# Token tiles 64 bytes further on in the turned stages, and another order of their products in three of them

### What is the reference?

```python
def swiglu(x, w_gate_up, w_down):
    gate, up = jnp.split(x @ w_gate_up, 2, axis=-1)      # (256, 1024) @ (1024, 5632)
    return (jax.nn.silu(gate) * up) @ w_down

def _conv_ffn(h, w_up, conv_w, w_down):
    u = h @ w_up                                         # (256, 1024) @ (1024, 5632)
    ...
    return (jax.nn.silu(a) * b) @ w_down
```

### What does the change do?

The tile of tokens becomes 128 bytes longer for each partition. The short convolution, the gated delta rule and the mixer keep their tokens at its start (`xhl`); the five up-projections write and read theirs 64 bytes further on (`far`). All that lies behind the tile in the on-chip memory moves by 128 bytes. Beside that the order of the products within a column block changes in three of the turned stages: in `ffn10` wide and narrow are taken in turn, chunk by chunk; in `ffn11` and `ffn2` each second column block takes its low parts first, except in a group's first tile. The number and the sizes of the products stay.

```diff
--- before.py
+++ after.py
@@ -234,8 +234,16 @@
 
         low = [at(f"low{i}", [P, ROWS * GW], raw_at + i * ROWS * GW * 4, F32R) for i in range(RAWS)]
         high = [sb(f"high{i}", [P, ROWS * GW], F32R) for i in range(HIGHS)]
-        xhl = sb("xhl", [P, DC, 2, SEQ], F32R)
+        tokens = sb("xhl", [P, DC * 2 * SEQ + 32], F32R)
+
+        def tokens_from(o):
+            return tokens[:, o:o + DC * 2 * SEQ].rearrange("p (c two t) -> p c two t", c=DC, two=2)
+        xhl, far = tokens_from(0), tokens_from(16)
         xh, xl = xhl[:, :, 0, :], xhl[:, :, 1, :]
+
+        def halves(s):
+            x = far if s.far else xhl
+            return x[:, :, 0, :], x[:, :, 1, :]
         slab_at = nc.sbuf_base
         slab = sb("slab", [P, 2 * FC * SEQ])
 
@@ -518,16 +526,31 @@
                     if i == 0 and c == 2 and second_pair is not None:
                         second_pair()
                     o = two[c // 2][:, c % 2, :]
-                    for kk in range(kn):
+                    def from_high(kk, start, stop=False):
                         cols = slice(kk * GW + c * P, kk * GW + (c + 1) * P)
                         if whole:
-                            nc.tensor.matmul(o, high[t % HIGHS][:, cols], xhl[:, k0 + kk, :, :].rearrange("p two t -> p (two t)"), start=(k0 + kk == 0), stop=False)
-                        else:
-                            nc.tensor.matmul(o[:, 0:SEQ], high[t % HIGHS][:, cols], xh[:, k0 + kk, :], start=(k0 + kk == 0), stop=False)
-                            nc.tensor.matmul(o[:, 0:SEQ], high[t % HIGHS][:, cols], xl[:, k0 + kk, :], start=False, stop=False)
-                    for kk in range(kn):
+                            return nc.tensor.matmul(o, high[t % HIGHS][:, cols], far[:, k0 + kk, :, :].rearrange("p two t -> p (two t)"), start=start, stop=stop)
+                        nc.tensor.matmul(o[:, 0:SEQ], high[t % HIGHS][:, cols], far[:, k0 + kk, 0, :], start=start, stop=False)
+                        return nc.tensor.matmul(o[:, 0:SEQ], high[t % HIGHS][:, cols], far[:, k0 + kk, 1, :], start=False, stop=stop)
+
+                    def from_low(kk, stop):
                         cols = slice(kk * GW + c * P, kk * GW + (c + 1) * P)
-                        mm = nc.tensor.matmul(o[:, 0:SEQ], low[t % RAWS][:, cols], xh[:, k0 + kk, :], start=False, stop=(k0 + kk == k - 1))
+                        return nc.tensor.matmul(o[:, 0:SEQ], low[t % RAWS][:, cols], far[:, k0 + kk, 0, :], start=False, stop=stop)
+                    last = k0 + kn == k
+                    if groups[gi][0] == "ffn10_up":
+                        for kk in range(kn):
+                            from_high(kk, k0 + kk == 0)
+                            mm = from_low(kk, last and kk == kn - 1)
+                    elif groups[gi][0] in ("ffn11_up", "ffn2_up") and c % 2 and k0:
+                        for kk in range(kn):
+                            from_low(kk, False)
+                        for kk in range(kn):
+                            mm = from_high(kk, False, last and kk == kn - 1)
+                    else:
+                        for kk in range(kn):
+                            from_high(kk, k0 + kk == 0)
+                        for kk in range(kn):
+                            mm = from_low(kk, last and kk == kn - 1)
                     if k0 + kn == k and c % 2:
                         mm.then_inc(acc_ready[c // 2], 1)
                     elif c == 3:
@@ -541,7 +564,7 @@
                 for i, t in enumerate(ts):
                     if tb == 0 and i == len(ts) - 1:
                         turn_x(pe, s, 1, 0)
-                    tile_products(pe, t, tb, xh, xl, before)
+                    tile_products(pe, t, tb, *halves(s), before)
                 if tb == 0:
                     turn_x(pe, s, 1, 1)
 
@@ -595,6 +618,7 @@
             mm.then_inc(tr_ready, 1)
 
         def x_high(act, s, tb, hs=range(2)):
+            xh, _ = halves(s)
             for h in hs:
                 u = s.norm_unit + 2 * tb + h
                 act.wait_ge(tr_ready, u + 1)
@@ -604,6 +628,7 @@
                                          scale=s.g0(ch)).then_inc(xh_ready, 1)
 
         def x_low(dve, s, tb, hs=range(2)):
+            xh, xl = halves(s)
             for h in hs:
                 u = s.norm_unit + 2 * tb + h
                 dve.wait_ge(xh_ready, 16 * s.n + 4 * (2 * tb + h) + 4)
@@ -800,6 +825,7 @@
         class TurnedUp:
+            far = True
...
         class ShortConv:
+            far = False
...
         class GatedDelta:
+            far = False
...
         class Mixer:
+            far = False
```

### What does the profiler show before the change?

The page is one execution under the profiler, slowest core; times in us unless marked ns, Lnnn a source line. Parts: engine busy times, 40 slices in busy tenths (PEclk is TensorE's granted clock), DMA queues, the critical chain, the costliest instruction groups (busy, mean ns, idle before and its releaser), DMA issues.

```text
span 1607.3 us, 27808 instructions
## 1 busy us (share of the span) xinstructions
PE 1590.6 (99%) x11143; PEld 1348.8 (84%) x11143; DVE 1046.0 (65%) x1600; ACT 906.1 (56%) x1383; POOL 268.8 (17%) x233
## 2 busy tenths in 40 slices
PE   9999999999999999999999999999999999999999
PEld 7888888888888888887777888888887787799997
DVE  6665576766556664588766566655657855869873
ACT  6565455655546654596555456554557632566652
POOL 2221001122101220024031001220040200014320
PEclk9999999999999999999999999999999999999999
DMA  8665565666556666553222347666453312556552
GB/s 281 191 190 186 188 202 177 190 185 193 189 180 206 187 190 192 186 158 96 89 80 93 105 144 224 191 190 196 145 174 118 93 29 93 163 178 184 184 184 92
DMA packets 209250, 261.90 MB, mean 163 GB/s; under 512 B 21803, under 2 KB 145122, under 8 KB 209122
## 3 DMA queue, kind: packets, MB, share of 16 engines
q1 hardware_dynamic: 208834, 259.60, 51.7%
q10 hardware_dynamic: 288, 0.52, 0.1%
HBM read 259.01 MB, written 1.05 MB: 162 GB/s over the span
## 4 chain that ended last, share of the span: by engine, by line
PE 91%; DVE 5%; ACT 2%; issue 1%; DMA 0%; SPq 0%; POOL 0%; DVEq 0%; ACTq 0%
PE acc L491 14%; PE acc L493 13%; PE acc L492 13%; PE acc L524 9%; PE acc L530 6%; PE aux L524 5%; PE tr L524 5%; PE tr L530 3%; PE aux L530 3%; DVE low L464 1%; PE acc L527 1%; PE acc L526 1%; PE aux L491 1%; ACT high L454 1%; PE aux L493 1%
## 5 line engine op out<-in xcount | busy, mean ns | idle before, releaser
L464 DVE TENSOR_TENSOR low<-raw,high 128x1024 fp32r<-128x1024 f32 (+1 forms) x488 | 591.7, 1224 | 346.3 <-ACT high L454 345.5
L454 ACT ACTIVATE high<-raw 128x1024 fp32r<-128x1024 f32 (+1 forms) x488 | 507.8, 1049 | 336.4 <-PE acc L493 170.6
L524 PE MATMUL acc<-xhl,high 128*128 128x512 f32 x640 | 201.3, 396 | 0.0
L491 PE MATMUL acc<-high,xhl 128*128 128x512 f32 (+2 forms) x464 | 190.4, 410 | 1.3 <-DVE low L464 0.5
L491 PE MATMUL acc<-high,hh 128*128 128x512 f32 x472 | 184.9, 392 | 0.0
L493 PE MATMUL acc<-high,hl 128*128 128x512 f32 x472 | 183.8, 389 | 0.0
L492 PE MATMUL acc<-low,hh 128*128 128x512 f32 x472 | 183.7, 389 | 0.0
L493 PE MATMUL acc<-high,xhl 128*128 128x512 f32 (+2 forms) x464 | 178.7, 385 | 0.0
L492 PE MATMUL acc<-low,xhl 128*128 128x512 f32 (+2 forms) x464 | 177.9, 383 | 0.0
L530 PEld LDWEIGHTS acc<-xhl,low 128*128 128x128 f32 x800 | 145.2, 189 | 28.3
L530 PE MATMUL acc<-xhl,low 128*128 128x256 f32 x800 | 158.0, 279 | 0.0
(11 more groups left out here) (526 smaller groups left out, 2734.1 us busy)
## 6 DMA issues: line engine op xcount, KB each, us to landing
raw<-in_ffn_w_gate_up SPq DMA_DIRECT2D x350, 256.0 KB, 3.1
raw<-in_ffn_w_down SPq DMA_DIRECT2D x176, 256.0 KB, 3.0
raw<-in_gdn_w_in SPq DMA_DIRECT2D x96, 256.0 KB, 3.0
raw<-in_ffn_up SPq DMA_DIRECT2D x88, 256.0 KB, 3.1
raw<-in_w_in SPq DMA_DIRECT2D x72, 256.0 KB, 2.9
raw<-in_sc_w_in SPq DMA_DIRECT2D x48, 256.0 KB, 3.1
raw<-in_ffn_down SPq DMA_DIRECT2D x44, 256.0 KB, 2.9
raw<-in_gdn_w_out SPq DMA_DIRECT2D x32, 256.0 KB, 2.9
```

The source lines that it names most:

```text
L454: nc.scalar.activation(high[t % HIGHS][:, 0:n], raw[t % RAWS][:, 0:n], ACT.Copy).then_inc(high_ready, 1)
L464: nc.vector.tensor_tensor(low[t % RAWS][:, 0:n], raw[t % RAWS][:, 0:n], high[t % HIGHS][:, 0:n].bitcast(F32), ALU.subtract).then_inc(low_r ...
L491: nc.tensor.matmul(o, a, wh, start=(k0 + kk == 0), stop=False)
L524: nc.tensor.matmul(o, high[t % HIGHS][:, cols], xhl[:, k0 + kk, :, :].rearrange("p two t -> p (two t)"), start=(k0 + kk == 0), stop=False)
```

### What were the times without the change?

| | before |
|---|---|
| time, median of 3 runs (lowest to highest) | 1609.94 us (1608.79 to 1609.98) |
| span of the profiled execution | 1607.3 us |
| TensorE matmul (PE) busy | 1590.6 us, 99% |
| weight load of TensorE (PEld) busy | 1348.8 us, 84% |
| VectorE (DVE), ScalarE (ACT) busy | 1046.0 us, 906.1 us |
| granted TensorE clock, in tenths of full speed | 9 in all 40 slices |
| share of PE in the chain of work that ended last | 91% |
| wide products of the turned stages | x1280 (L524, on acc, aux and tr) |
| narrow products with the low part | x1600 (L530, 320 of them in ffn2) |

### What happened to the run time?

Change in run time: +0.4%.

The changed kernel takes 1615.42 us (median of 3 runs, 1614.92 to 1616.36), against 1609.94 us before: a ratio of 1.004, with a 95% interval of 1.0027 to 1.0054. It is slower by 5.5 us: little, but clear of the scatter of the runs. The span of the profiled execution went from 1607.3 to 1613.2 us, the granted clock is still 9 in all 40 slices, and PE is still busy for 99% of the span and 92% of the chain that ended last. So it is TensorE's own pace that changed, and it is read stage by stage.

The account below looks back on a forecast made before the run. TensorE, busy for 99% of the span, was taken as the bound, so only the distance between starts could shrink: 4 ns on each of 640 blocks, 2.6 us, giving about 1607.3 us. Predicted: 1607.0 us, range 1600 to 1612 us.

Parts of the forecast that it names:

- the two sides of the sum: Turned products: addresses disturbing less could gain 7 to 10 us more; shifted rows or size switches could make about 1616 us.
- a yardstick for a pure stream of wide products: Where TensorE does nothing but wide products, it starts one every 0.2265 us (4.53 us for 20).
- The 13 ns or so that a product seemed to cost beyond its columns: Every product, either size: about 13 ns, same whether tokens flow or are loaded, so the shift was expected not to touch it.
- an effect of addresses: Turned products: if loads and flowing tokens disturbed each other by address, 2 or 3 ns off each of 3520, 7 to 10 us.
- 4 ns a block: Turned stages with two wide and two narrow products: mixing sizes costs about 4 ns on each of 640 blocks, 2.6 us.
- nothing in `ffn2`: ffn2's 160 blocks hold one size only, so a new order has nothing to remove there.
- The switch of sizes: ffn10: switching size after every product, or the shifted rows, might cost some 2 ns per turned product; chance of slower 0.16.
- the forecast's 1616 us for the slow side: Strongest way to slower: shifted rows or ffn10's size switches cost some 2 ns per turned product, about 1616 us; slower 0.16.

### Why was the prediction wrong?

The main cause of the slowdown lies outside the stages that the change was aimed at. The token tile grew by 128 bytes, so the hidden tiles behind it (`hh` and `hl`, which TensorE loads in the down-projections) moved by 128 bytes against the streamed weights, and the 1401 products measured that load them became 6 ns slower on average (227.0 to 232.95 ns): 8.4 us. With those 128 bytes alone the kernel took 1618.09 us against 1609.01 us; with the whole change but the hidden tiles laid ahead of the tokens, where their distance from the weights differs from the old one by a multiple of 4096 bytes, it took 1606.4 us; and with 128 bytes ahead of everything, so that no distance changed, 1608.7 us against 1608.96 us.

In what follows a turned stage is one in which a block of the weight is loaded and the tokens flow past it, 512 columns in a wide product and 256 in a narrow one; a block is two wide and two narrow products, in `ffn2` six narrow ones.

- **The step that failed: no term for what lies behind the tile.** The prediction counted 3520 turned products, 1280 of them wide, and took the two sides of the sum from these alone. It gave the down-projections only as a yardstick for a pure stream of wide products, as though the change could not reach them, though the change was known to move all that lies behind the tokens. That missing term is +8.4 us, the largest of the sum below.
- **The 13 ns or so that a product seemed to cost beyond its columns, taken to be the same whether the tokens flow or are loaded, and so not touched by the shift: wrong.** The same cost at one spacing does not show that it is independent of the spacing. With the shift and the old orders a turned wide product goes from 233.3 to 229.3 ns, a narrow one beside it from 115.2 to 116.1, and the narrow ones of `ffn2`, where no wide ones stand between them, from 120.1 to 118.0. In the first groups of the up-projections, where the shifted tokens are loaded, a product goes the other way, from 228.3 to 233.3 ns, 1.1 us in all. The prediction did allow for an effect of addresses, but only as a gain, and only in the turned stages.
- **The gain in the turned stages: right in direction, too small.** Forecast were 4 ns a block, taken as the cost of mixing the sizes (0.697 us a block against 0.693 for two wide and two narrow products in stages of one size), 2.6 us over four stages, and nothing in `ffn2`. The shift takes 6 to 7 ns a block (0.697 to 0.690 us), about 1.0 us in each of the four stages when the order is that of before, and 2.1 us in `ffn2` (116.14 to 114.05): 6.1 us in all, 564.16 to 558.02 us. A block now takes less than the 0.693 us that was taken as the floor, and the stage of one size gained too: so what the shift took off was not only a cost of mixing sizes.
- **The switch of sizes: feared on the slow side, and real, but small.** Taking wide and narrow in turn costs `ffn10` 1.6 us without the shift (111.99 to 113.59) and 2.5 us with it (111.02 to 113.48), 2.5 to 4 ns for each of its 640 products. The low parts first in each second block change `ffn11` by +0.5 us without the shift and +0.1 with it, and `ffn2` by nothing without it and -0.2 with it. That the forecast's 1616 us for the slow side came near the time is luck: it wanted 2 ns on each of the 3520 turned products (7.0 us, which by its own count makes 1617), and every turned stage but `ffn10` became faster.

Put together: hidden tiles +8.4, first groups +1.1, shift in the turned stages -6.1, orders +2.3, which is 5.7 us of the 5.9 us by which the span grew. TensorE is busy for 99% of the span, and as the sum agrees with the span, nothing hid much of these terms.

### What carries over to other kernels?

A buffer that grows moves everything laid out behind it: where an engine sets the pace for 99% of the span, list what it reads from the moved buffers, and give each of them a term, or keep their spacing by laying the longer buffer behind them. Here that rearrangement alone turned a loss of 0.4% into a gain of 0.17% (0.9983, 0.9974 to 0.9993). A few nanoseconds a product are read from the distance between starts of many products in a row, with a stage that the change leaves alone as the control.

### What did the runs show of the hardware?

- In these runs the pace of TensorE depends on the distance in memory between the tile that it loads and the tile that flows past it. With 128 bytes put between weights and hidden tiles 20 products take 4.65 us, in the timeline of PE in `ffn01`'s down-projection:

```profile
439.82 0.39 PE L492 MATMUL acc<-high,hh 128*128 128x512 f32 x1
...
444.47 0.39 PE L494 MATMUL acc<-high,hl 128*128 128x512 f32 x1
```

  With the same 128 bytes ahead of everything, so that the distances stay, 20 products take 4.54 us:

```profile
439.78 0.39 PE L492 MATMUL acc<-high,hh 128*128 128x512 f32 x1
...
444.32 0.39 PE L494 MATMUL acc<-high,hl 128*128 128x512 f32 x1
```

- Nothing needs to write to the weights for this. After the last tile of the weight has been split, no engine and no transfer writes to the weight tiles any more, and 59 products of the last down-projection are left. In the kernel before they take 13.37 us, 0.2266 us each:

```profile
1589.04 1.23 DVE L464 TENSOR_TENSOR low<-raw,high 128x1024 fp32r<-128x1024 f32 x1 [1.50 <-ACT high L454]
...
1590.41 0.39 PE L491 MATMUL acc<-high,hh 128*128 128x512 f32 x1
...
1603.78 0.39 PE L493 MATMUL acc<-high,hl 128*128 128x512 f32 x1
```

  With 128 bytes between weights and hidden tiles they take 13.70 us, 0.2322 us each:

```profile
1596.99 1.23 DVE L465 TENSOR_TENSOR low<-raw,high 128x1024 fp32r<-128x1024 f32 x1 [1.56 <-ACT high L455]
...
1598.43 0.39 PE L492 MATMUL acc<-high,hh 128*128 128x512 f32 x1
...
1612.13 0.39 PE L494 MATMUL acc<-high,hl 128*128 128x512 f32 x1
```

- The sign depends on the spacing from which the tiles start. Before, the pieces of the weights, the tokens and the hidden tiles began at multiples of 512 bytes from one another. From there, where the weights flow, 64 or 128 bytes off made each product 5 to 6 ns slower; where the tokens flow, 64 bytes off made, in the order of before, a wide product 4 ns and a narrow one of `ffn2` 2.2 ns faster. But it is not the flowing side alone that decides. The tokens that the last 96 products of the gated delta rule's output projection load lie in the `arena`, which by the sizes of the buffers ahead of it does not begin at a multiple of 512 bytes from the weights. There the weights flow too, and the same 128 bytes made a product 4 ns faster (233.3 to 229.2 ns, 91 products measured). In the kernel before 30 products take 7.00 us, 0.2333 us each:

```profile
947.95 0.40 PE L491 MATMUL acc<-high,gdn_hh 128*128 128x512 f32 x1
...
954.95 0.40 PE L491 MATMUL acc<-high,gdn_hh 128*128 128x512 f32 x1
```

  In the changed kernel 30 take 6.86 us, 0.2287 us each:

```profile
953.15 0.39 PE L499 MATMUL acc<-high,gdn_hh 128*128 128x512 f32 x1
...
960.01 0.39 PE L499 MATMUL acc<-high,gdn_hh 128*128 128x512 f32 x1
```

  With the 128 bytes behind the tokens alone these products take 229.2 ns on average too, and with 128 bytes ahead of everything 233.3 as before. So neither side of the shift is the good one as such. Why this is so, and how the pace runs over other distances, no run here shows.
- The Trainium skill, page "SBUF — State Buffer", section "Who interferes with whom", gives TensorE two independent read ports, one for the flowing operand and one for the weight load, and says that it never waits on anyone. Read so that the two reads cost each other nothing, the two tiles' distance should not matter; the runs here, 232.5 ns against 227.0 ns a product with 128 bytes alone between them, do not agree with that, and the measurement decides. Whether it is these two reads that meet, no run here shows.
